# A hybrid state-space block on eight cores: v and the pooling mixer ahead of u, half of the output projection beside the last state rounds

## The chip, the cores and the metric

One Trainium2 chip, all eight cores, one launch. Each core computes 64 of the 512 positions (its "own" rows) and reads every weight itself; nothing is exchanged between the cores. The time is that of the slowest core, in microseconds.

## The reference

x is 512 x 2048, float32. What is computed, cut to what matters:

```
h = RMSNorm(x);  [u | v] = h @ w_in                      # 2048 -> 1024 + 1024
y_ssm:  64 groups of 16 channels drive a 64-dim complex diagonal state each,
        bu = B_bar u;  s_t = lam_bar s_(t-1) + bu_t;  y = Re(C s) + D u
        g = gelu(y);  y_ssm = g * sigmoid(g @ w_glu + b_glu)
y_pool: v in 4 channel groups, mean over the last 2/4/8/16 positions minus the token,
        a 256 x 256 map for each group, bias, scale
x = x + [y_ssm | y_pool] @ w_out
x = x + (silu(h2 @ w_gate) * (h2 @ w_up)) @ w_down       # h2 = RMSNorm(x), D_FF = 5632
out = RMSNorm(x)
```

lam_bar, B_bar and the powers of lam_bar are worked out on the chip from the parameters.

## The kernel before

All weights come as 169 tiles of 1 MB (128 x 2048 float32), in the order of a list, tile_stream. TensorE takes the tiles in that order; the SP queue issues their loads in the same order, each when the place that it goes to is free. The places ("raw" slots, 8 KB of each partition) are a plan written down as constants; many lie in memory that something else uses first: the normalised input H, x, or the arrays of the state mixer. load(n) (the waits are at line 390, the DMA at line 432) waits until the tile that had the slot is used.

**u.** A core needs the states of all positions in front of its own, so u is computed for 512 positions, v only for 80 (64 own and 16 in front). u is computed in float32r with both factors split in a high and a low part: u = H_hi W_hi + H_hi W_lo + H_lo W_hi (lines 1343 to 1345), 48 matmuls of 512 columns for a tile. ScalarE makes the high parts ("hi", line 474, and x_hi, line 477) and VectorE the low ones in place ("lo", line 794, and x_lo, line 800); the low parts of tiles 1, 2 and 4 are made by GpSimd. The first four u tiles (half 0, kq 0 to 3) give 512 of the channels, the second four the others. v uses the weights as they are (line 1356). Row norms: ScalarE squares x, GpSimd sums the squares (line 740), a matmul ("rstd") sums over the partitions; the factor is applied when u and v leave PSUM.

**States.** Four rounds of 16 groups. For each round a table of powers of lam_bar (lam_table: round 0 by VectorE inside powers_and_table and last_of_table, rounds 1 to 3 by GpSimd) is transposed by TensorE ("lamTr", "lamTi", copied out by ScalarE); "Z" multiplies it with U of the positions in front; "ut", "bu" make the input of the own positions; VectorE rotates ("rot", with a phase table), adds the state in front ("front"), scans and rotates back ("own"), "C" multiplies with the C matrix, "y" and "gelu" finish it. "C" of round 3 (C3) is the last; the vector add behind it empties its bank ("C emptied"), and waits such as wait_emptied(sp, LAST_C) stand for that. output_products and output_blocks make the C matrix on GpSimd.

These small steps stand among the tiles on TensorE's queue at places written by hand: place(n, s, job) puts a job behind step s of tile n (a u tile has 16 steps of three matmuls, an other tile up to four). ScalarE, VectorE and GpSimd each have an order written by hand as well. Every engine runs its own order and waits on semaphores.

**Behind the states.** w_glu (4 tiles), the sigmoid, the output projection (16 tiles, rows 8 to 15 with the pooled half first), then 11 blocks of the feed-forward part with 12 tiles each (4 gate, 4 up, 4 down).

The stream before: 8 u, 8 v, glu, pool, 3 glu, out 8 to 15, out 0 to 7, feed-forward from tile 37 on.

## Time and profile before

| | |
|---|---|
| median of 3 runs | 687.37 us (687.29 to 696.49) |
| the profiled execution | 687.77 us |
| its span, slowest core (core 3) | 686.2 us |
| spans of the cores | 675.9 to 686.2 us |
| DMA, whole span | 185.97 MB, mean 271 GB/s |
| busy: TensorE / VectorE / ScalarE / GpSimd | 480.6 / 197.5 / 77.5 / 138.4 us |

The span is the time from the first to the last instruction of one core in one profiled execution; the run's own time is 1.6 us longer. Busy times are sums over one engine; they say how much an engine did, not what the end waited for. "Idle before <-releaser" is the time in which an engine had nothing to do ahead of an instruction, and what ended it.

### The profile page before, as it was taken

What the parts mean: (1) busy time and instruction counts of PE and PEld (TensorE: products, weight loads), DVE (VectorE), ACT (ScalarE), POOL (GpSimd) and SP (SyncE); (2) the same over time, 40 slices, a digit from 0 to 9 for tenths busy, and PEclk for the clock granted to TensorE, in tenths of its full rate; (3) what the DMA queues carried; (4) which work ended last, traced back from release to release, by engine and by line L of the source; (5) the groups of instructions that cost most, each with busy time, mean ns of one, the idle gap of its engine ahead of it and who ended that gap; (6) DMA issues with size and microseconds to landing.
All of it is one profiled execution on the core that took longest, in us unless ns stands there. A gap on an engine that the chain in (4) does not pass through costs nothing.

```text
span 686.2 us, 8082 instructions; the slowest of 8 cores (675.9 to 686.2 us)
## 1 busy us (share of the span) xinstructions
PE 480.6 (70%) x3080; PEld 284.4 (41%) x3080; DVE 197.5 (29%) x355; ACT 77.5 (11%) x124; POOL 138.4 (20%) x151
## 2 busy tenths in 40 slices
PE   1980869989998998667565666666665656666563
PEld 1870657867553634442333333242423233232321
DVE  4898987798388202000000000000000000000001
ACT  4560140211310201100000000000000000000002
POOL 0594739798850000000000000000000000000000
PEclk9995786999999999999999999999999999999998
DMA  8902010446996999999999999999999999999981
GB/s 250 329 26 82 11 62 1 184 123 182 273 332 191 288 327 335 351 350 343 317 347 343 346 342 326 344 344 347 343 340 339 333 347 342 340 336 341 344 298 42
DMA packets 26117, 185.97 MB, mean 271 GB/s; under 512 B 2912, under 2 KB 2912, under 8 KB 3936
## 3 DMA queue, kind: packets, MB, share of 16 engines
q1 hardware_dynamic: 26080, 185.46, 80.9%
q8 instruction: 25, 0.41, 0.2%
q14 instruction: 12, 0.10, 0.1%
HBM read 184.93 MB, written 0.52 MB: 270 GB/s over the span
## 4 chain that ended last, share of the span: by engine, by line
SPq 54%; DVE 13%; DMA 12%; PE 11%; issue 5%; POOL 4%; ACT 1%; DVEq 0%; POOLq 0%; ACTq 0%
SPq L432 53%; DMA raw<-weights 10%; PE ps L1356 2%; PE ps L1343 2%; PE ps L1266 2%; DMA xs<-xT 2%; POOL lam L663 1%; PE ps L1344 1%; PE ps L1345 1%; DVE lam_tmp_dve L652 1%; POOL lam L651 1%; DVE par L784 1%; DVE ZZ L780 1%; DVE par L780 1%; DVE par L789 1%
## 5 line engine op out<-in xcount | busy, mean ns | idle before, releaser
L1223 PE MATMUL ps<-raw,H 128*64 128x256 f32 x1408 | 171.4, 384 | 101.4 <-DMA raw<-weights 101.4
L1223 PEld LDWEIGHTS ps<-raw,H 128*64 128x64 f32 x1408 | 111.0, 136 | 164.7 <-issue 141.8
L1223 PE MATMUL ps<-raw,F 128*64 128x512 f32 x352 | 86.4, 609 | 46.4 <-DMA raw<-weights 46.4
L1147 DVE SCALAR_TENSOR_TENSOR fr<-ps,fin,sl 128x256 f32<-128x256 f32 x11 | 5.3, 483 | 377.1 <-PE ps L1223 377.1
L765 POOL TENSOR_TENSOR gres<-res_row,gfin 128x512 f32<-128x512 f32 x1 | 1.3, 1272 | 477.4 <-DVE res_row L1204 477.4
L1343 PE MATMUL ps<-w_hi,H_hi 128*128 128x512 f32 x128 | 56.2, 439 | 35.5 <-DVE w_lo L794 20.0
L1223 PEld LDWEIGHTS ps<-raw,F 128*64 128x64 f32 x352 | 25.3, 137 | 96.0 <-issue 96.0
L1344 PE MATMUL ps<-w_lo,H_hi 128*128 128x512 f32 x128 | 53.8, 420 | 0.0
L1345 PE MATMUL ps<-w_hi,H_lo 128*128 128x512 f32 x128 | 53.4, 417 | 0.0
L1343 PEld LDWEIGHTS ps<-w_hi,H_hi 128*128 128x128 f32 x128 | 26.1, 204 | 42.4 <-issue 36.5
L1356 PE MATMUL ps<-raw,xg 128*80 128x512 f32 x64 | 31.6, 623 | 0.0
L1345 PEld LDWEIGHTS ps<-w_hi,H_lo 128*128 128x128 f32 x128 | 26.3, 206 | 6.1
L1344 PEld LDWEIGHTS ps<-w_lo,H_hi 128*128 128x128 f32 x128 | 26.3, 206 | 4.7
L579 ACT COPY F<-ps 128x256 f32<-128x256 f32 x11 | 4.1, 372 | 201.2 <-PE ps L1230 201.2
L663 POOL TENSOR_TENSOR lam<-lam,lam_tmp_pool 128x512 f32<-128x512 f32 (+5 forms) x24 | 24.1, 1004 | 3.4
L572 ACT ACTIVATE sl<-ps,fin 128x256 f32<-128x256 f32 x11 | 5.2, 474 | 171.7 <-PE ps L1223 171.7
L1266 PEld LDWEIGHTS ps<-u_ownT,bb 32*128 32x128 f32 x128 | 17.6, 209 | 10.8 <-issue 10.8
L740 POOL TENSOR_TENSOR sqsum<-sqsum,sqb 128x512 f32<-128x512 f32 x15 | 21.3, 1419 | 1.9
L652 POOL TENSOR_TENSOR lam_tmp_pool<-lam,powers_signed 128x512 f32<-128x512 f32 (+5 forms) x24 | 21.1, 881 | 0.0
L1266 PE MATMUL ps<-u_ownT,bb 32*128 32x64 f32 x128 | 19.9, 300 | 0.8 <-ACT u_ownT L532 0.8
L651 POOL TENSOR_TENSOR lam<-lam,powers 128x512 f32<-128x512 f32 (+5 forms) x24 | 19.3, 806 | 3.4
L732 POOL TENSOR_TENSOR w_lo<-raw,w_hi 128x2048 fp32r<-128x2048 f32 x3 | 14.2, 4736 | 24.6 <-ACT w_hi L474 24.4
(175 smaller groups left out, 443.5 us busy)
## 6 DMA issues: line engine op xcount, KB each, us to landing
raw<-weights SPq DMA_DIRECT2D x169, 1024.0 KB, 33.5
xs<-xT SPq DMA_DIRECT2D x3, 1024.0 KB, 18.4
bb<-blocks SPq DMA_DIRECT2D x1, 1536.0 KB, 27.5
xs<-xT SPq DMA_DIRECT2D x2, 512.0 KB, 10.8
c_in<-c_in SPq DMA_DIRECT2D x1, 512.0 KB, 4.0
x_rows<-x_own SPq DMA_DIRECT2D x1, 512.0 KB, 14.4
gfin<-norm_final SPq DMA_DIRECT2D x2, 256.0 KB, 15.3
out_rows<-res_row SPq DMA_DIRECT2D x2, 256.0 KB, 2.2
```

What stands on the lines that cost most here:

```text
L432: sp.dma_start(raw[RAW_SLOT[n]][:, :], weights[n]).then_inc(raw_full[RAW_SLOT[n]], 16)
L651: step(eng.tensor_tensor(dst, lam[:, :, ks, src], one_bc(lp, i, 0, r, n)[:, :, ks, :], mult))
L652: step(eng.tensor_tensor(t, lam[:, ::-1, ks, src], power_bc(lps, i, r, n)[:, :, ks, :], mult))
L663: last = eng.tensor_tensor(dst, dst, t, add)
L732: nc.gpsimd.tensor_tensor(w_lo[RAW_SLOT[n]][:, :], raw[RAW_SLOT[n]][:, :], w_hi[HI_SLOT[n]][:, :].bitcast(f32), sub).then_inc(lo_pool, 1)
L740: nc.gpsimd.tensor_tensor(sqsum[:, :], sqsum[:, :], sqb[k % len(sqb)][:, :], add).then_inc(sq_added, 1)
L1223: ins = mm(ps[OWN * h:OWN * h + OWN, bank, at_:at_ + n], stationary, moving[:, n * h:n * h + n], start=first, stop=last)
L1266: ins = mm(ps[:, 6 + c, OWN * k:OWN * k + OWN], bb[rows, o + P * n:o + P * n + P], u_ownT[rows, n, :], start=True, stop=True)
L1343: mm(o, H_hi[:, kt, ts_], hi[:, cols], start=kt == 0, stop=False)
L1344: mm(o, H_hi[:, kt, ts_], lo[:, cols], start=False, stop=False)
L1345: ins = mm(o, H_lo[:, kt, ts_], hi[:, cols], start=False, stop=kt == KT - 1)
L1356: ins = mm(ps[0:VT, a, :], xg[:, kt, :], raw[RAW_SLOT[n]][:, NW * s:NW * s + NW], start=kt == 0, stop=kt == KT - 1)
```

## The change

The stream becomes: 8 v, u(0,0), pool, u(0,1) to u(0,3), u(1,0) to u(1,3), out 8 to 15, 4 glu, out 0 to 7, feed-forward. By number: v 0 to 7, u00 is 8, pool 9, u01 to u03 are 10 to 12, u10 to u13 are 13 to 16, out 8 to 15 are 17 to 24, glu 25 to 28, out 0 to 7 are 29 to 36.

- v takes its input from a small array of its own, x_near (80 columns, 0.66 MB), with its own row norm ("near" and "vr"), and its own banks.
- x goes to the place of H_lo, and slots 3 to 5 and 16 to 19 lie where x was. There are 20 slots in place of 19. The list RAW_SLOT is written out. The loads of tiles 38 to 44, into the arrays of the state mixer, wait for C3 or the last gelu.
- All low parts of weights are made by VectorE. VectorE computes the parameters, all powers and the first lam table ahead of the first u tile.
- ScalarE squares each quarter of x right behind its high part. There are three square buffers in place of four, so square k waits for sum k - 3, and x_lo(k) waits for square k.
- GpSimd makes output_products, sums 1 to 3, output_blocks, sums 4 to 11, lam table 1, sums 12 to 15, then the rest.
- The order of the small steps among the tiles is new; output tiles 17 to 24 stand among the steps of rounds 2 and 3.
- x_own is loaded into res_row; inverse_root's counts go up by one, as there is one more root.

The core of the diff:

```diff
 def tile_stream():
-    t = [("u", half, kq) for half in range(2) for kq in range(4)]
-    t += [("v", half, kq) for half in range(2) for kq in range(4)]
-    t += [("glu", 0, 0), ("pool", 0, 0), ("glu", 1, 0)] + [("glu", half, 1) for half in range(2)]
-    t += [("out", kt, 0) for kt in (*range(8, 16), *range(8))]
+    t = [("v", half, kq) for half in range(2) for kq in range(4)]
+    t += [("u", 0, 0), ("pool", 0, 0)] + [("u", 0, kq) for kq in range(1, 4)]
+    t += [("u", 1, kq) for kq in range(4)] + [("out", kt, 0) for kt in range(8, 16)]
+    t += [("glu", half, kq) for kq in range(2) for half in range(2)]
+    t += [("out", kt, 0) for kt in range(8)]
...
+U_TILES = [n for n in range(TILES) if split(n)]
+NEAR_DONE = AT["v", 1, 3]
+LAST_FRONT = AT["u", 0, 3]
+GLU = AT["glu", 0, 0]
+OLD, H_SLOTS, HI_SLOTS, SSM_SLOTS = (0, 1, 2), range(6, 14), (14, 15), (3, 4, 16, 17, 18, 19, 5)
+RAW_SLOT = [0, 1, 2, 3, 4, 5, 0, 1, 2, 3, 4, 5, 3, 0, 1, 2, 6, 10, 0, 7, 11, 1, 8, 12, 2,
+            6, 9, 13, 14, 15, 10, 0, 7, 11, 1, 8, 12, 2, *SSM_SLOTS]
+SLOTS = 20
+RAW_SLOT += [RAW_SLOT[-SLOTS + k % SLOTS] for k in range(TILES - len(RAW_SLOT))]
+RAW_BEFORE = [max((m for m in range(n) if RAW_SLOT[m] == RAW_SLOT[n]), default=None) for n in range(TILES)]
+FIRST_SSM = RAW_SLOT.index(16)
...
-def lo_by_pool(n):
-    return n in (1, 2, 4)
...
-    raw_at = [R_RAW + 8 * KB * i for i in range(3)] + [R_H + (24 + 8 * i) * KB for i in range(4)] + \
-        [R_X + (52 + 8 * i) * KB for i in range(3)] + [R_H + 8 * KB * i for i in range(2)] + \
-        [R_HI, R_H + 16 * KB, R_HI + 8 * KB, R_H + 56 * KB] + [R_X + 8 * KB * i for i in range(3)]
+    raw_at = [R_RAW + 8 * KB * i for i in range(3)] + [R_X, R_X + 8 * KB, R_X + 24 * KB] + \
+        [R_H + 8 * KB * i for i in range(8)] + [R_HI, R_HI + 8 * KB] + \
+        [R_X + 8 * KB * i for i in (2, 6, 7, 8)]
...
-        place(3, 3, ("rstd", 0))
-        place(3, 14, ("lamTr", 0))
-        place(3, 15, ("lamTi", 0))
-        place(4, 3, ("ut", 0))
-        place_bu(0, (4, 6), (4, 7), (4, 8), (4, 9))
-        place(4, 11, ("Z", 0))
-        place(5, 1, ("lamTr", 1))
-        place(5, 5, ("lamTi", 1))
-        place_bu(1, (5, 8), (5, 9), (5, 10), (5, 11))
-        place(5, 13, ("Z", 1))
-        place(6, 13, ("lamTr", 2))
-        place(7, 1, ("C", 0))
-        place(7, 5, ("lamTi", 2))
-        place(7, 15, ("C", 1), ("ut", 1))
-        place_bu(2, (8, 1), (8, 2), (8, 3), (9, 0))
-        place(9, 1, ("Z", 2))
-        place(9, 3, ("lamTr", 3))
-        place(10, 1, ("lamTi", 3))
-        place_bu(3, (10, 3), (11, 0), (11, 1), (11, 2))
-        place(11, 3, ("Z", 3))
-        place(14, 0, ("C", 2))
-        place(16, 1, ("pmat", 0))
-        place(16, 3, ("C", 3))
-        place(18, 2, ("jpool", 0))
-        place(22, 1, ("jglu", 0))
+        place(1, 3, ("vr", 0))
+        place(8, 3, ("pmat", 0))
+        place(10, 1, ("jpool", 0))
+        place(10, 5, ("lamTr", 0))
+        place(10, 9, ("lamTi", 0))
+        place(12, 9, ("rstd", 0))
+        place(13, 4, ("ut", 0))
+        place_bu(0, (13, 7), (13, 8), (13, 9), (13, 10))
+        place(13, 12, ("Z", 0))
+        place(14, 1, ("lamTr", 1))
+        place(14, 5, ("lamTi", 1))
+        place_bu(1, (14, 8), (14, 9), (14, 10), (14, 11))
+        place(14, 13, ("Z", 1))
+        place(15, 13, ("lamTr", 2))
+        place(16, 1, ("C", 0))
+        place(16, 5, ("lamTi", 2))
+        place(16, 15, ("C", 1), ("ut", 1))
+        place_bu(2, (16, 15), (16, 15), (16, 15), (16, 15))
+        place(16, 15, ("Z", 2))
+        place(18, 3, ("lamTr", 3), ("lamTi", 3))
+        place_bu(3, (19, 3), (19, 3), (20, 1), (20, 3))
+        place(21, 3, ("Z", 3))
+        place(22, 3, ("C", 2))
+        place(26, 3, ("C", 3))
+        place(28, 3, ("jglu", 0))
...
+                slot = RAW_SLOT[n]
+                if RAW_BEFORE[n] is not None:
                     wait_tile(sp, RAW_BEFORE[n])
-                elif RAW_SLOT[n] in RAW_AFTER:
-                    wait_tile(sp, RAW_AFTER[RAW_SLOT[n]])
-                    sp.wait_ge(xg_rdy, 1)
-                elif RAW_SLOT[n] in RAW_AFTER_SSM:
-                    wait_emptied(sp, LAST_C)
-                sp.dma_start(raw[RAW_SLOT[n]][:, :], weights[n]).then_inc(raw_full[RAW_SLOT[n]], 16)
+                elif slot in H_SLOTS:
+                    wait_tile(sp, AT["u", 1, (slot - 6) % 4])
+                elif slot in HI_SLOTS:
+                    wait_tile(sp, AT["u", 1, 3])
+                if slot in SSM_SLOTS and FIRST_SSM - 2 <= n < FIRST_SSM - 2 + len(SSM_SLOTS):
+                    if slot == 5:
+                        sp.wait_ge(g_rdy, ROUNDS)
+                    else:
+                        wait_emptied(sp, LAST_C)
+                sp.dma_start(raw[slot][:, :], weights[n]).then_inc(raw_full[slot], 16)
             def load_x(q):
                 sp.dma_start(xs[:, 4 * q:4 * q + 4, :], xT[q]).then_inc(x_full[q], 16)
             sp.dma_start(cs[:, :], small).then_inc(cs_full, 16)
-            load(0)
-            for k, full in ((0, x_first_full), (2, x_full[0])):
-                sp.dma_start(xs[:, k:k + 2, :], xT[0, :, k:k + 2]).then_inc(full, 16)
-            load(1)
+            sp.dma_start(xn[:, :, :], x_near).then_inc(xn_full, 16)
+            for n in range(6):
+                load(n)
+            sp.dma_start(c_in[:, :, :, :], c_raw_in).then_inc(c_full, 16)
+            load(6)
+            load_x(0)
+            load(7)
+            load(8)
+            load(9)
             load_x(1)
+            load(10)
             load_x(2)
-            load(2)
+            load(11)
             load_x(3)
+            load(12)
+            load(13)
+            wait_aux(sp, ("jpool", 0))
+            sp.wait_ge(cf_rdy, 2)
             sp.dma_start(bb[:, :], blocks).then_inc(bb_full, 16)
-            load(3)
-            sp.wait_ge(h_lo, KT)
-            sp.wait_ge(squared, KT)
-            sp.dma_start(c_in[:, :, :, :], c_raw_in).then_inc(c_full, 16)
-            for n in range(4, TILES):
+            for n in range(14, TILES):
+                if n == FIRST_SSM:
+                    wait_tile(sp, AT["out", 15, 0])
+                    sp.dma_start(res_row[:, :, :], x_own).then_inc(xo_full, 16)
                 load(n)
-                if n == LATE_IN_XG + 2:
-                    sp.dma_start(x_rows[:, :, :], x_own).then_inc(xo_full, 16)
+                if n == FIRST_SSM + 6:
...
+            def x_square(k):
+                if k > len(sqb):
+                    act.wait_ge(sq_added, k - len(sqb))
+                if k == len(sqb):
+                    act.wait_ge(c_folded, 1)
+                dst = sqb[(k - 1) % len(sqb)] if k else sqsum
+                nc.scalar.activation(dst[:, :], xs[:, k, :], ACT.Square).then_inc(squared, 1)
+            def x_parts(q):
+                x_hi(q)
+                for k in range(4 * q, 4 * q + 4):
+                    x_square(k)
...
+            small_act("near sq", 0)
             small_act("trig", 0)
-            x_hi(2)
-            hi(2)
-            x_hi(3)
-            x_square(4, 13)
-            hi(3)
-            x_square(13, KT)
-            hi(4)
+            small_act("near root", 0)
+            small_act("v", 0)
+            x_parts(0)
+            act.wait_ge(raw_full[RAW_SLOT[U_TILES[0]]], 16 * RAW_USE[U_TILES[0]])
+            for k in range(4):
+                first_hi(k)
+            small_act("v", 1)
+            x_parts(1)
+            small_act("pl", 0)
+            hi(U_TILES[1])
+            small_act("pm", 0)
+            small_act("lamTr", 0)
+            small_act("lamTi", 0)
+            x_parts(2)
+            hi(U_TILES[2])
+            x_parts(3)
+            hi(U_TILES[3])
+            hi(U_TILES[4])
             small_act("root", 0)
-            for n in range(4, 10):
-                if 4 < n < U_DONE:
-                    hi(n)
-                for kind, r in acts.get(n, ()):
-                    small_act(kind, r)
+            small_act("u", 0)
+            small_act("ut", 0)
+            hi(U_TILES[5])
+            small_act("lamTr", 1)
+            small_act("lamTi", 1)
+            hi(U_TILES[6])
+            hi(U_TILES[7])
+            small_act("lamTr", 2)
+            small_act("gelu", 0)
+            small_act("lamTi", 2)
+            small_act("u", 1)
+            small_act("ut", 1)
+            small_act("gelu", 1)
+            small_act("lamTr", 3)
+            small_act("lamTi", 3)
+            small_act("gelu", 2)
+            small_act("gelu", 3)
...
-            lo(1)
-            add_squares(1, 4)
-            lo(2)
-            add_squares(4, 8)
-            add_squares(8, KT)
+                    nc.gpsimd.tensor_tensor(sqsum[:, :], sqsum[:, :], sqb[(k - 1) % len(sqb)][:, :], add) \
+                        .then_inc(sq_added, 1)
             gp.wait_ge(factor_rdy, 1)
             gp.wait_ge(c_full, 16)
             output_products(nc.gpsimd, step, settle)
-            lo(4)
+            nc.gpsimd.memset(cft[:, 0, 0:1], 0.0).then_inc(c_folded, 1)
+            add_squares(1, 4)
+            wait_tile(gp, NEAR_DONE)
+            output_blocks(nc.gpsimd, gp, step, settle)
+            add_squares(4, 12)
             gp.wait_ge(powers_rdy, 1)
             for r in range(1, ROUNDS):
                 wait_aux(gp, ("lamTi", r - 1))
                 lam_table(nc.gpsimd, step, settle, lam_tmp[1], r)
                 if r == 1:
-                    output_blocks(nc.gpsimd, gp, step, settle)
+                    add_squares(12, KT)
...
+            dve.wait_ge(cs_full, 16)
+            dve.wait_ge(xn_full, 16)
+            nc.vector.tensor_tensor(xg[:, :, :], xn[:, :, :], gain.unsqueeze(2).to_broadcast([P, KT, VT]), mult) \
+                .then_inc(xg_rdy, 1)
             parameters_step()
+            near_sums()
+            parameters_until_phase()
+            near_mean_square()
+            parameters_after_phase(near_root)
+            powers_and_table(0, 6)
+            last_of_table()
+            last_powers()
+            n = U_TILES[0]
             for k in range(5):
                 if k < 4:
                     cols = slice(NW * k, NW * k + NW)
                     dve.wait_ge(*((hi_part, k + 1) if k < 3 else (hi_done, 1)))
-                    nc.vector.tensor_tensor(w_lo[RAW_SLOT[0]][:, cols], raw[RAW_SLOT[0]][:, cols],
-                                            w_hi[HI_SLOT[0]][:, cols].bitcast(f32), sub) \
+                    nc.vector.tensor_tensor(w_lo[RAW_SLOT[n]][:, cols], raw[RAW_SLOT[n]][:, cols],
+                                            w_hi[HI_SLOT[n]][:, cols].bitcast(f32), sub) \
                         .then_inc(lo_part if k < 3 else lo_dve, 1)
                 if k:
                     x_lo(k - 1, k)
-            parameters_until_phase()
-            x_lo(7, 8)
-            parameters_after_phase()
-            powers_and_table(0, 4)
-            lo(3)
-            powers_and_table(4, 6)
-            token_mean()
-            last_of_table()
-            token_rstd()
-            dve.wait_ge(squared, KT)
-            dve.wait_ge(h_lo, KT)
-            nc.vector.memset(U[0:OWN, U_INDEX[3], :], 0.0).then_inc(u_cleared, 1)
-            last_powers()
+            x_lo(4, 8)
+            lo(U_TILES[1])
+            small_dve("pmx", 0)
             phase_table(nc.vector, step, settle, ph_tmp[0], 0, 2 * RK)
             dve.wait_ge(ph_rdy, 1)
-            lo(5)
-            small_dve("xg", 0)
+            x_lo(8, 12)
+            lo(U_TILES[2])
+            x_lo(12, 16)
+            lo(U_TILES[3])
+            lo(U_TILES[4])
+            token_mean()
+            token_rstd()
+            wait_tile(dve, LAST_FRONT)
+            nc.vector.memset(U[0:OWN, U_INDEX[3], :], 0.0).then_inc(u_cleared, 1)
+            lo(U_TILES[5])
             small_dve("skip", 0)
             small_dve("rot", 0)
             small_dve("front", 0)
-            lo(6)
+            lo(U_TILES[6])
             dve.wait_ge(cf_rdy, 2)
             small_dve("own", 0)
+            lo(U_TILES[7])
             small_dve("rot", 1)
-            lo(7)
             small_dve("front", 1)
-            for n in (7, 8):
-                for kind, r in dves.get(n, ()):
-                    small_dve(kind, r)
+            small_dve("own", 1)
+            small_dve("y", 0)
+            small_dve("y", 1)
+            small_dve("skip", 1)
+            small_dve("rot", 2)
+            small_dve("front", 2)
+            small_dve("own", 2)
+            small_dve("rot", 3)
+            small_dve("front", 3)
+            small_dve("y", 2)
+            small_dve("own", 3)
+            small_dve("y", 3)
```

## Rows read from the trace of the kernel before

**Rows 1.** The page, slices: mean GB/s of the DMA in 40 slices of 17.2 us.

```profile
GB/s 250 329 26 82 11 62 1 184 123 182 273 332 191 288 327 335 351 350 343 317 347 343 346 342 326 344 344 347 343 340 339 333 347 342 340 336 341 344 298 42
```

**Rows 2.** Timeline of TensorE: start us, length us, engine, line, operation, tiles, count [idle before <-releaser].

```profile
14.15 0.76 PE L1343 MATMUL ps<-w_hi,H_hi 128*128 128x512 f32 x1 [14.15 <-DVE H_lo L800]
...
38.13 0.39 PE L1345 MATMUL ps<-w_hi,H_lo 128*128 128x512 f32 x1
...
71.01 0.76 PE L1343 MATMUL ps<-w_hi,H_hi 128*128 128x512 f32 x1 [20.02 <-DVE w_lo L794]
...
94.71 0.48 PE L1343 MATMUL ps<-w_hi,H_hi 128*128 128x512 f32 x1
...
226.07 0.69 PE L1288 MATMUL ps<-SS,cf 128*32 128x64 f32 x32
...
272.08 1.95 PE L1223 MATMUL ps<-raw,H 128*64 128x256 f32 x16 [1.22 <-DMA raw<-weights]
...
674.76 1.94 PE L1223 MATMUL ps<-raw,F 128*64 128x512 f32 x8 [0.52 <-DMA raw<-weights]
```

**Rows 3.** Waits of the SP queue: total us, times, longest.

```profile
SPq L390 <- PE ps L1345: 124.6, 6, 30.1
```

**Rows 4.** The loads of the weights: time from issue to landing.

```profile
DMA to landing us min/median/max: 5.5/33.5/39.1
```

**Rows 5.** Timeline of VectorE.

```profile
4.79 0.18 DVE L786 TENSOR_SCALAR par<-consts 128x32 f32<-128x32 f32 x1 [4.79 <-DMA consts<-small]
...
8.40 0.18 DVE L842 COPY par<-pari 128x32 f32<-128x32 f32 x1
...
39.54 0.74 DVE L800 SCALAR_TENSOR_TENSOR H_lo<-xs,consts,H_hi 128x512 fp32r<-128x512 f32 x1
...
58.54 0.07 DVE L640 MEMSET lam<- 128x8 f32 x1
...
67.81 2.94 DVE L794 TENSOR_TENSOR w_lo<-raw,w_hi 128x2048 fp32r<-128x2048 f32 x1 [0.17 <-DVE powers_signed L924]
...
85.02 0.28 DVE L780 TENSOR_TENSOR powers<-powers 128x128 f32<-128x128 f32 x1
...
89.41 0.69 DVE L911 TENSOR_TENSOR lam<-lam,lam_tmp_dve 128x512 f32<-128x512 f32 x1
...
182.75 0.69 DVE L780 TENSOR_TENSOR ZZ<-ps,ph 128x512 f32<-128x512 f32 x1 [4.79 <-PE ps L1266]
```

**Rows 6.** Timeline of GpSimd.

```profile
39.52 18.13 POOL L740 TENSOR_TENSOR sqsum<-sqsum,sqb 128x512 f32<-128x512 f32 x12
...
66.53 1.06 POOL L695 TENSOR_TENSOR cfo<-c_in,par 128x512 f32<-128x512 f32 x1 [8.88 <-DMA c_in<-c_in]
...
75.95 1.67 POOL L705 TENSOR_SCALAR cfo<-cfo 128x512 f32<-128x512 f32 x1 [0.17 <-POOL cfo L703]
...
95.38 0.23 POOL L651 TENSOR_TENSOR lam<-lam,powers 128x16 f32<-128x16 f32 x1
...
119.53 1.30 POOL L663 TENSOR_TENSOR lam<-lam,lam_tmp_pool 128x512 f32<-128x512 f32 x1
...
169.64 0.40 POOL L651 TENSOR_TENSOR lam<-lam,powers 128x16 f32<-128x16 f32 x1
...
186.18 1.53 POOL L663 TENSOR_TENSOR lam<-lam,lam_tmp_pool 128x512 f32<-128x512 f32 x1
```

**Rows 7.** Groups of instructions by line, shapes apart: busy us, mean ns | idle before.

```profile
L474 ACT CAST w_hi<-raw 128x2048 fp32r<-128x2048 f32 x7 | 13.3, 1905 | 30.8 <-DMA raw<-weights 19.6 <-PE ps L1345 11.2
...
L477 ACT ACTIVATE H_hi<-xs,consts 128x512 fp32r<-128x512 f32 x16 | 10.4, 714 | 1.8 <-DMA xs<-xT 1.8
...
L1368 PE MATMUL ps<-raw,PL 128*64 128x256 f32 x16 | 2.0, 388 | 0.0
...
L1356 PE MATMUL ps<-raw,xg 128*80 128x512 f32 x64 | 31.6, 623 | 0.0
```

**Rows 8.** Timeline of TensorE: one transposition of lam.

```profile
126.59 1.03 PE L1245 MATMUL ps<-consts,lam 128*128 128x128 f32 x8
```

More of the change, by code:

```diff
@@ L925, in signed, with parameters_after_phase @@
                 settle()
[L927 to L928 removed]
+            def parameters_after_phase(between):
+                exp_parts(v_[4], v_[0], v_[1], v_[2])
+                between()
                 tt(v_[11], v_[2], v_[0], mult)
```

262 lines of the change are left out of this document (116 added, 146 removed).

## The prediction

> **What bounds the kernel now.** I read the slices of the page first, above all the line of bytes per second. From slice 14 on the DMA moves 317 to 351 GB/s almost without a break, and in the first thirteen slices it has holes down to 1 GB/s [rows 1]. Then the matmuls of the feed-forward part: tile 39 starts at 272.08 and tile 168 at 674.76, both released by their own load [rows 2]. That is 129 tiles in 402.7 us, 3.12 us a tile, and it is transfer alone. So there are two stretches: one up to the last output matmuls of the states, C3 at 226.07 [rows 2], which a chain of compute sets, and one behind it which the bytes still missing set. In the first, the SP queue waits 124.6 us for u tiles to be used up [rows 3]: memory is full, not the bus. The price of everything is then: a tile that is loaded before C3 saves 3.12 us behind it; a microsecond by which C3 slips costs one.
>
> **The loads.** Before, tile 39 lands at 272.1, 46 us after C3. After, the slot list lets tiles 0 to 37 be issued before C3, as they wait only for v, u and output tiles that TensorE has used by then; tiles 38 to 43 wait for C3 emptied, 44 for the last gelu. Tile 38 thus lands at C3 + 1.0 (matmuls 0.7 and the vector add 0.3) + 5.5 (the shortest landing of a tile [rows 4]), and the rest follows: 130 tiles x 3.12 = 405.9, x_own and the final gain 3.1 (0.5 MB each), and from the last landing to the end what it is now, 686.2 - 674.8 = 11.4. So end = C3 + 426.9. Between C3 and the first gate tile all that is needed is in memory, and with 20 slots in turn no load waits for a use: after C3 come eleven loads (38 to 48) at once, 34 us of transfer, and tile 29, which frees the slot of 49, is used some 12 us after C3. With C3 where it is the kernel would end at 653. It breaks even at C3 = 259.3. All depends on where C3 goes.
>
> **Step A, VectorE up to factor_rdy.** It starts when the constants and x_near are in. The constants alone are in at 4.79 [rows 5], the first slice moves 250 GB/s [rows 1]; 1.03 MB take until 7.7. Then xg 1.9 (1280 elements, from 2.94 for 2048 [rows 5]); parameters_step 3.8 (4.79 to 8.58 [rows 5]); the sums of x_near 1.5; parameters_until_phase, 13 dependent steps at about 0.28, 3.6; near_mean_square waits for "vr" behind the second v tile, some 2; exp_parts again 3.8, the root 1.4, the rest of parameters_after_phase about 5. End about 32. GpSimd does nothing here, as it waits for factor_rdy itself, so these are undisturbed durations.
>
> **Step B, VectorE up to the first w_lo.** Now the whole power and table work stands ahead of the first u tile: powers_and_table(0, 6), last_of_table, last_powers. Undisturbed: four doublings 58.54 to 67.81 less two x_lo (1.3) and a disturbed last copy, 7; the next two, with twice and four times the elements, 5.3; last_of_table 85.02 to 90.1, 5.0; last_powers 1.5. Together 18.8 [rows 5]. But in just that time GpSimd has output_products (66.53 to 77.62, 11.1 [rows 6]), three square sums, output_blocks (a memset and two copies of 1024 elements, some 4) and four more sums: 26 us without a gap. Before, while it summed twelve squares in 18.1 us [rows 6], VectorE came from 39.54 to 58.54 [rows 5] with work that undisturbed takes 6.5 to 7.5, some 38% of its speed; during output_products, with longer instructions, about 45%. At 38 to 45% the 26 us hold 11 of the 18.8 us; the other 8 to 9 follow. VectorE is free at 67. Without any disturbance it were 51: these are the ends, and I take 67, by the rows in which the same instructions met the same sums. The Trainium skill, page SBUF — State Buffer, section Who interferes with whom, says that a VectorE instruction with two SBUF inputs and a GpSimd instruction that reads SBUF exclude each other for their whole length; by that the two durations nearly add and VectorE is free at 71, four later. Two quarters of w_lo and an H_lo bring the first u matmul to S = 69 (before: 14.15). v and its pooling, on TensorE from 11 to 43, hide under this and cost nothing; were that cover gone, v is 64 matmuls, up to 31.6 [rows 7].
>
> **Step C, from S to the first tile of the second half.** Tile u00 starts at half clock like the first before (two tiles in 24.4 us [rows 2], of which the second is 10.9): 13.4, pool 2.0 and the pooling matrices, with as many matmuls, 2.0 [rows 7]: u01 starts at S + 17.4. Ten blocks of it (6.8), jpool 0.7 and both lam transpositions (1.0 each at full clock [rows 8]) bring "lamTi 0" at S + 27. Here stands what I think decides. ScalarE has x_parts(2) behind the copy of lamTi 0; GpSimd adds squares 8 to 11 behind them and then goes into lam_table(1); only behind that table does it add square 12; and the ring of three buffers makes ScalarE's square 15 wait for that very sum. Behind square 15 on ScalarE's queue stand hi of u03 and of u10, and x_lo(15) on VectorE waits for it too. So: copy 1.1, four H_hi 2.6 [rows 7], four sums 6.0, lam_table 18.1 (169.64 to 187.71, the least disturbed; the first one took 95.38 to 120.83, 25.5 [rows 6]; VectorE has little to do here, so I take the lower), sum 1.4, square 0.6, hi 1.9 [rows 7], w_lo 2.9 [rows 5]. u03 starts at S + 62, although u02 ended near S + 49. u03 itself: 71.01 to 94.71 before [rows 2], less a stall of 4.8 and two lam transpositions of 3.3, 15.6 with the row sums in it; 1 for the copies of the rows. u10 starts at S + 78 = 147; before 94.71 [rows 2]. The SP queue adds nothing: tile 12 waits for pool used (S + 17.4) and is in 6 us later.
>
> **Step D, from u10 to C3.** Before 94.71 to 226.07, 131.4 [rows 2]. The small steps stand at nearly the same places in the four u tiles, and the GpSimd chain behind lamTi 1 is unchanged. The v matmuls between the parts of "bu 2" go, so the rotation that began at 182.75 [rows 5] begins 3 earlier; from there on VectorE is busy up to C3 in either kernel, and the eight output tiles (1.7 each) that now stand among those rounds lie beside it. 128.4. C3 = 147 + 128.4 = 275.4.
>
> **The sum.** 275.4 + 426.9 = 702.3 of span against 686.2: 16.1 more. The profiled run took 687.8 with a span of 686.2 and the median of the runs is 687.4, so I put the change on the median: 703. The twelve tiles of lead gain 34, the later C3 takes 49.
>
> **Rivals.**
> (1) VectorE isn't held up by GpSimd in step B: the two mostly miss each other, as VectorE's instructions of 0.2 us can lie in the gaps. For it: GpSimd has a settle between most steps. Against it: [rows 5, 6], where just such instructions took two and a half times as long. VectorE free at 51, C3 at 259.4, end at 686.3, 687: not slower. This decides from C3 = 259 down, that is from 16 us less than my sum.
> (2) The second half is faster than before: GpSimd has its first table behind it, and TensorE, with u tiles on end, holds its full clock, where it went through part of u10 at half clock. Up to 8 less: 695.
> (3) lam_table(1) is disturbed like the first one before, 25.5 in place of 18.1: 711.
> (4) The two engines exclude each other completely in step B. GpSimd's steps of 512 elements last 1.06 undisturbed [rows 6], which makes some 20 of its 26 us its own; they add in full to the 18.8: VectorE free at 71, four later, 707.
> (5) The change doesn't do what it says: tiles 30 to 37 wait for output tiles 17 to 24, and these stand behind the third lam table and the waits of the last rounds on TensorE's queue. If those eight aren't in by C3, 8 x 3.12 = 25 more: 728. Against it: TensorE is done with tile 24 some 6 us before C3.
>
> **How the numbers follow.** Forecast 0.50 (696 to 710 around 703), rivals 0.15, 0.15, 0.10, 0.05, 0.05. What this kernel's measurement can tell from no change is 2%, 13.7 us: faster is below 673.6, slower above 701.1. Slower: 0.30 of my forecast's half, and rivals 3, 4 and 5: 0.50. Within: the other 0.20, rival 2, and rival 1 but for 0.03: 0.47. Faster, if rivals 1 and 2 come together and more than I price: 0.03. The range leaves out rival 5 above and the rare case below: 686 to 716.
>
> **What would show it.** First u matmul at 69 (rival 1: 53); u03's first matmul waiting about 12 us for w_lo, which waits for hi, which waits for the sum of square 12; u10 at 147; C3 at 275; a DMA hole just before C3 and none behind it; tile 38 landing at C3 + 6.5. I am wrong if C3 is below 259, or if the tile after tile 37 lands much later than C3 + 7.

## The result, and the profile after

The changed kernel takes **710.62 us** (median of 4 runs, 710.32 to 711.83) against 687.29 of the kernel before on the same chip: a ratio of **1.0355**, 95% interval 1.0323 to 1.0388, slower. The forecast was 703, slower than 2%, in a range of 686 to 716. The time is in the range, 8 above the middle, and just outside the band of 696 to 710 to which the prediction gave half of its chance. Some executions of each kernel are slow ones, a few per cent longer at a lower granted clock on one die, and the measured times and ratios below leave them out.

The page's slices of the changed kernel (17.7 us each), the line that answers to [rows 1]:

```profile
GB/s 257 332 341 106 15 313 0 0 1 127 53 295 274 148 275 174 306 316 346 343 344 320 341 343 346 343 324 340 347 343 342 313 335 341 347 341 340 324 343 90
```

Counted from nought, slices 6 to 8 (106 to 160 us) hold nothing, and the unbroken stretch over 300 GB/s begins at slice 16 (284 us), where it began at slice 14 (241 us) in [rows 1]. The timeline of TensorE (start us, length us, engine, line, operation, tiles, count, and in brackets the idle time before and its releaser) gives the stages, to be laid beside [rows 2]:

```profile
11.66 1.97 PE L1390 MATMUL ps<-raw,xg 128*80 128x512 f32 x2 [11.66 <-DMA raw<-weights]
...
68.74 0.77 PE L1379 MATMUL ps<-w_hi,H_hi 128*128 128x512 f32 x1 [26.82 <-DVE H_lo L806]
...
94.50 1.03 PE L1281 MATMUL ps<-consts,lam 128*128 128x128 f32 x8
...
109.50 0.76 PE L1379 MATMUL ps<-w_hi,H_hi 128*128 128x512 f32 x1 [9.88 <-DVE w_lo L799]
...
134.20 0.77 PE L1379 MATMUL ps<-w_hi,H_hi 128*128 128x512 f32 x1 [10.82 <-DVE w_lo L799]
...
150.24 0.47 PE L1379 MATMUL ps<-w_hi,H_hi 128*128 128x512 f32 x1 [1.65 <-ACT U L501]
...
278.47 0.69 PE L1324 MATMUL ps<-SS,cf 128*32 128x64 f32 x32 [1.59 <-DVE SS L1081]
...
697.68 1.94 PE L1257 MATMUL ps<-raw,F 128*64 128x512 f32 x8 [0.51 <-DMA raw<-weights]
```

Read the idle times in brackets in order: 26.8 us for H_lo before the first u tile, which starts at 68.7 (forecast 69), 9.9 before u tile 2, 10.8 before u tile 3 (forecast 12), and 1.7 before u10, which starts at 150.2 (forecast 147). C3 starts at 278.5 (forecast 275.4). From C3 to the end of the span, 709.1, are 430.6 us; before they were 686.2 - 226.1 = 460.1 [rows 2]. So the difference of the two profiled spans, 22.9 us, is 52.4 of a later C3 less 29.5 given back behind it.

The timelines of VectorE and then GpSimd from factor_rdy on (same columns), beside [rows 5, 6]:

```profile
31.35 1.18 DVE L786 TENSOR_TENSOR powers<-powers 128x128 f32<-128x128 f32 x1
32.45 1.14 DVE L786 TENSOR_TENSOR power_tmp<-powers,powers_signed 128x128 f32<-128x128 f32 x1
...
65.08 0.28 DVE L786 TENSOR_TENSOR power_tmp<-powers,powers_signed 128x128 f32<-128x128 f32 x1
...
66.64 1.29 DVE L1181 TENSOR_TENSOR w_lo<-raw,w_hi 128x512 fp32r<-128x512 f32 x2 [0.17 <-DVE power_tmp L921]
...
106.94 2.31 DVE L799 TENSOR_TENSOR w_lo<-raw,w_hi 128x2048 fp32r<-128x2048 f32 x1
...
129.53 1.13 DVE L806 SCALAR_TENSOR_TENSOR H_lo<-xs,consts,H_hi 128x512 fp32r<-128x512 f32 x1 [18.29 <-ACT sqb L479]
```

```profile
31.32 1.06 POOL L707 TENSOR_TENSOR cfo<-c_in,par 128x512 f32<-128x512 f32 x1 [30.62 <-DVE par L967]
32.33 1.11 POOL L708 TENSOR_TENSOR cft<-c_in,par 128x512 f32<-128x512 f32 x1
...
40.47 4.15 POOL L746 TENSOR_TENSOR sqsum<-sqsum,sqb 128x512 f32<-128x512 f32 x3
...
100.17 6.29 POOL L746 TENSOR_TENSOR sqsum<-sqsum,sqb 128x512 f32<-128x512 f32 x4 [43.37 <-ACT sqb L479]
...
107.06 2.27 POOL L664 TENSOR_TENSOR lam_tmp_pool<-lam,powers_signed 128x16 f32<-128x16 f32 x1
...
126.22 1.26 POOL L675 TENSOR_TENSOR lam<-lam,lam_tmp_pool 128x512 f32<-128x512 f32 x1
127.44 7.63 POOL L746 TENSOR_TENSOR sqsum<-sqsum,sqb 128x512 f32<-128x512 f32 x4
```

Two things are seen here. The same VectorE instruction, one 128x128 product of the powers, takes 1.14 us at 32.45, where a GpSimd product of 1.11 us runs, and 0.28 at 65.08, where GpSimd is idle. And the wait of 18.3 us at 129.53 hangs on ScalarE's square 15, which hangs on the sum at 127.44, which stands behind the whole second lam table (106.4 to 127.5). ScalarE's timeline closes the chain:

```profile
128.80 0.63 ACT L479 ACTIVATE sqb<-xs 128x512 f32<-128x512 f32 x1 [20.82 <-POOL sqsum L746]
129.33 3.68 ACT L463 CAST w_hi<-raw 128x2048 fp32r<-128x2048 f32 x2
```

The rows by stage (stretch in us, length, busy time of TensorE, its weight load, VectorE, ScalarE and GpSimd, mean granted clock, share of the DMA, GB/s):

```profile
0.00:68.70 68.70, 30.26 (x66) 10.24 (x66) 50.39 (x150) 17.33 (x28) 21.71 (x22) 0.84 0.81 267
68.70:134.20 65.50, 44.76 (x197) 35.77 (x197) 33.17 (x43) 19.80 (x26) 30.87 (x34) 0.79 0.28 89
134.20:150.20 16.00, 14.39 (x56) 11.50 (x56) 4.51 (x8) 1.00 (x3) 0.87 (x1) 0.84 0.00 0
150.20:278.50 128.30, 112.88 (x834) 83.07 (x836) 86.97 (x132) 20.18 (x30) 63.88 (x92) 0.86 0.51 177
278.50:348.00 69.50, 63.63 (x428) 33.93 (x428) 6.35 (x15) 8.72 (x15) 0.00 (x0) 0.86 0.98 319
348.00:697.00 349.00, 224.42 (x1492) 116.41 (x1490) 4.35 (x9) 7.62 (x18) 0.00 (x0) 0.99 0.99 335
```

The fifth row is one that was forecast wrongly in size: TensorE has all tiles it needs (its first wait for a load behind C3 is at 348.5), but the bus moves 319 GB/s there and not the 335 of the row below. (335 - 319) / 335 x 69.5 = 3.3 us of what the stage behind C3 is longer than forecast (430.6 against 426.9).

The SP queue (total us, times, longest) waits as long for the u tiles as in [rows 3], but mostly in one stretch:

```profile
SPq L372 <- PE ps L1381: 124.8, 4, 80.5
...
SPq L372 <- PE ps L1257: 49.0, 8, 21.6
...
SPq L365 <- DVE y_sb L1096: 5.8, 1, 5.8
```

Its total for u tiles is 124.8 us (124.6 before), now with one stretch of 80.5. The wait for C3 emptied (y_sb) is 5.8 us only, so the tiles up to 37 were issued ahead of the end of C3, as forecast.

### The profile page after: what moved, and what is told of

It reads as the page before. It is cut to its first block, busy times and chain, and to the rows that moved or that the text cites. A ratio compares the mean times of both kernels' runs of the same rounds, so it can differ in the third digit from the quotient of the medians.

```text
span 709.1 us, 8115 instructions; the slowest of 8 cores (701.3 to 709.1 us)
## 1 busy us (share of the span) xinstructions
PE 493.0 (70%) x3080; PEld 292.0 (41%) x3080; DVE 188.8 (27%) x364; ACT 78.3 (11%) x126; POOL 118.6 (17%) x149
## 4 chain that ended last, share of the span: by engine, by line
SPq 47%; PE 20%; DVE 15%; DMA 6%; issue 5%; POOL 3%; ACT 2%; DVEq 0%; POOLq 0%; ACTq 0%
SPq L414 47%; DMA raw<-weights 6%; PE ps L1257 5%; PE ps L1379 3%; PE ps L1381 3%; PE ps L1380 3%; PE ps L1302 2%; DVE hT L786 2%; DVE powers L786 2%; DVE ZZ L786 1%; PE ps L1390 1%; POOL lam_tmp_pool L664 1%; DVE ZZ L1072 1%; DVE hA L786 1%; DVE lam L663 1%
## 5 line engine op out<-in xcount | busy, mean ns | idle before, releaser
L1257 PE MATMUL ps<-raw,H 128*64 128x256 f32 x1408 | 174.0, 392 | 80.1 <-DMA raw<-weights 80.1
L1257 PE MATMUL ps<-raw,F 128*64 128x512 f32 x352 | 88.8, 625 | 45.0 <-DMA raw<-weights 45.0
L1379 PE MATMUL ps<-w_hi,H_hi 128*128 128x512 f32 x128 | 56.7, 443 | 49.3 <-DVE H_lo L806 26.8
L1390 PE MATMUL ps<-raw,xg 128*80 128x512 f32 x64 | 30.3, 633 | 11.7 <-DMA raw<-weights 11.7
L675 POOL TENSOR_TENSOR lam<-lam,lam_tmp_pool 128x512 f32<-128x512 f32 (+5 forms) x24 | 26.0, 1082 | 3.4
L1302 PE MATMUL ps<-u_ownT,bb 32*128 32x64 f32 x128 | 21.8, 321 | 1.7 <-ACT u_ownT L532 1.1
L799 DVE TENSOR_TENSOR w_lo<-raw,w_hi 128x2048 fp32r<-128x2048 f32 x7 | 17.4, 2494 | 20.9 <-ACT w_hi L463 20.9
L1302 PEld LDWEIGHTS ps<-u_ownT,bb 32*128 32x128 f32 x128 | 19.5, 229 | 8.0 <-issue 8.0
L1390 PEld LDWEIGHTS ps<-raw,xg 128*80 128x80 f32 x64 | 10.0, 161 | 30.3 <-issue 30.3
L806 DVE SCALAR_TENSOR_TENSOR H_lo<-xs,consts,H_hi 128x512 fp32r<-128x512 f32 x16 | 15.4, 1015 | 18.5 <-ACT sqb L479 18.3
## 6 DMA issues: line engine op xcount, KB each, us to landing
bb<-blocks SPq DMA_DIRECT2D x1, 1536.0 KB, 12.9
```

The lines of the kernel that those rows point to most:

```text
L675: last = eng.tensor_tensor(dst, dst, t, add)
L799: nc.vector.tensor_tensor(w_lo[RAW_SLOT[n]][:, :], raw[RAW_SLOT[n]][:, :], w_hi[HI_SLOT[n]][:, :].bitcast(f32), sub).then_inc(lo_dve, 1)
L806: nc.vector.scalar_tensor_tensor(out=H_lo[:, k, :], in0=xs[:, k, :], scalar=gain[:, k:k + 1], in1=H_hi[:, k, :].bitcast(f32), op0=mult, op ...
L1257: ins = mm(ps[OWN * h:OWN * h + OWN, bank, at_:at_ + n], stationary, moving[:, n * h:n * h + n], start=first, stop=last)
L1302: ins = mm(ps[:, 6 + c, OWN * k:OWN * k + OWN], bb[rows, o + P * n:o + P * n + P], u_ownT[rows, n, :], start=True, stop=True)
L1379: mm(o, H_hi[:, kt, ts_], hi[:, cols], start=kt == 0, stop=False)
```

## The experiments

The theory in one line: end = C3 + a constant; C3 is late because VectorE's powers stand ahead of the u tiles and run beside GpSimd, and because u tile 3 waits for a sum that stands behind GpSimd's second lam table. The main rivals: that GpSimd doesn't hold VectorE up, and that the later tiles aren't loaded ahead of C3. All ratios are to the kernel before on the same chip, with their 95% interval. "After" is 1.0355. The kernel before took 686.4 to 691.3 us on the chips used, so microseconds of two runs on different chips compare to about 4 us, and ratios are the safer guide. The same holds inside one execution: C3 of the changed kernel starts at 277.9 to 279.4 on four of its cores, and of number 4, in which nothing ahead of C3 was touched, at 277.6 to 281.5.

**1. GpSimd's sums ahead of its second lam table** (undoes the second wait alone).

```
-            add_squares(4, 12)
+            add_squares(4, KT)
             gp.wait_ge(powers_rdy, 1)
             for r in range(1, ROUNDS):
                 wait_aux(gp, ("lamTi", r - 1))
                 lam_table(nc.gpsimd, step, settle, lam_tmp[1], r)
-                if r == 1:
-                    add_squares(12, KT)
-                else:
+                if r > 1:
```

> Only GpSimd's order differs from the changed kernel: square sums 12 to 15 stand ahead of lam table 1. My theory (u03 is held by the sum of square 12 behind that table): u03 starts where u02 ends, at 123.4 instead of 134.2, so u10 and C3 come 10.8 us earlier and the kernel takes 700 (710.6 - 10.8), 1.018 of before. Rival (something else holds u03, such as its load or the low parts on VectorE, or the later lam table 1 gives it back in the second half): 708 to 711.

Measured: 700.83 us, **1.0153** (1.0113 to 1.0193). The wait ahead of u tile 3 is gone, u10 starts at 136.9 instead of 150.2, and C3:

```profile
268.88 1.04 PE L1322 MATMUL ps<-SS,cf 128*32 128x64 f32 x32 [2.89 <-DVE SS L1079]
```

C3 + 430.2 = 699.1, the span. 13.3 us gained at u10 (10.8 expected), 9.6 at C3, 10.0 in the span: the second wait is real, and here the end follows C3 one for one.

**2. The first u tile ahead of the powers** (undoes the first wait alone): VectorE's table and powers are cut in pieces between its w_lo and H_lo.

```
-            powers_and_table(0, 6)
-            last_of_table()
-            last_powers()
+            powers_and_table(0, 2)
             ... w_lo and H_lo of u tile 0, in pieces ...
+            powers_and_table(2, 4)
             x_lo(4, 8)
             lo(U_TILES[1])
+            powers_and_table(4, 6)
             small_dve("pmx", 0)
+            last_of_table()
+            last_powers()
             phase_table(nc.vector, step, settle, ph_tmp[0], 0, 2 * RK)
```

> Only VectorE's order differs from the changed kernel: the first u tile's low parts stand behind the second doubling of the powers, not behind all of them. Theory (VectorE's list ahead of u sets the start of u): first u matmul at 44 instead of 68.7, TensorE then waits for the lam table, lamTi 0 at about 74 instead of 94.5, u10 and C3 some 20 us earlier, 690. Rival (the chain over the lam table, the squares and lam table 1 keeps its length from its own start, as VectorE's work is only moved): 10 us or less, 700 or more.

Measured: 702.94 us, **1.0184** (1.0145 to 1.0222). The first u matmul comes at 46.3, 22.4 us earlier, but u10 at 137.3, only 12.9 earlier. TensorE now waits 7.3 us inside u tile 1 for the last lam instruction, which ends at 76.0 where it ended at 65.0, so the transposition lamTi 0 comes at 82.2 (94.5 in the changed kernel), and all that hangs on them, the sum of square 12 and u tile 3, keeps its distance: the wait ahead of u tile 3 is 11.4 us. C3 comes at 271.6, and the span is 8.9 us shorter. The rest of the 22.4 had only moved to another wait. My theory (690) missed; the rival (the chain keeps its length, 700 or more) fits.

**3. Both together.**

> Both reorderings together. If they act on the same chain one behind the other they add: 20 + 11 = 31 us less, 680 (0.989 of before). If the second half of u then finds its lam table 1 late, as it now begins behind four more sums, some of it is given back: 685 to 690.

Measured: 686.51 us against 691.3 of the kernel before, **0.9932** (0.9891 to 0.9972). The two repairs take back all that the change had lost, and a little more. The full sum of both gains (680) did not come; the time is in the second range, 685 to 690. C3:

```profile
255.20 0.69 PE L1324 MATMUL ps<-SS,cf 128*32 128x64 f32 x32 [1.74 <-DVE SS L1079]
```

255.2 + 427.7 = 682.9, the span. The forecast's break-even of C3 = 259.3 is borne out: 4 us under it, and the span is 3.3 under the 686.2 of before. Number 8 comes closer still: its C3 is at 258.2 and its span 686.0.

**4. Tiles 30 to 37 held back until C3** (takes away the lead only, 8 of the 12 tiles).

```
+                if 30 <= n < FIRST_SSM - 2:
+                    wait_emptied(sp, LAST_C)
```

> The changed kernel, but the loads of tiles 30 to 37 wait for C3 emptied. C3 stays at 278.5. If a tile of lead is worth its 3.12 us of transfer: 8 x 3.12 = 25 us more, 735 (1.070 of before). If the lead is hidden anyway, because the output projection behind C3 needs TensorE for 27 us in which the loads run: under 5 us more, 715 or less.

Measured: 737.27 us, **1.0674** (1.0635 to 1.0713). The SP queue's wait for C3 emptied grows from 5.8 to 40.4 us, in the waits of the SP queue:

```profile
SPq L365 <- DVE y_sb L1098: 40.4, 1, 40.4
```

C3 is at 281.0 and the end of the span at 736.5: C3 + 455.5 in place of C3 + 430.6. 24.9 us for 8 tiles is 3.11 us a tile, the price that [rows 2] gave (3.12). The ratios say a little less: 1.0674 - 1.0355 is 3.2% of 687, some 22 us, with an uncertainty of some 3.5 us from the two intervals. So in the changed kernel these eight are in, or nearly in, by C3: rival 5 of the prediction is ruled out, and its price was right within that uncertainty.

**5. Without the output products** (takes away GpSimd's work beside the powers).

```
-            output_products(nc.gpsimd, step, settle)
 ...
-                eng.tensor_copy(cf[rows, :, :, cols], cfo[rows, :, :, :]).then_inc(cf_rdy, 1)
+                eng.memset(cf[rows, 0, 0:1, cols], 0.0).then_inc(cf_rdy, 1)
```

> The changed kernel with GpSimd's seven instructions of the output products and its two copies into the C matrix left out, so the C matrix stays zero and the outputs lack the C contribution; nothing else differs. It takes away about 9 us of the GpSimd work that runs beside VectorE's powers. Theory (in stage B VectorE is held up by GpSimd's running instructions, 16.7 us lost in the changed kernel): VectorE ends its powers some 7 to 10 us earlier (57 to 60 instead of 66.5), the first u matmul comes at 59 to 62 instead of 68.7, C3 at about 270 instead of 278.5, and the time falls to about 702, ratio to the kernel before about 1.020. Rival (VectorE's powers are slow by themselves or wait for a transfer): powers still end at 66, time stays at 710, ratio 1.035.

Measured: 703.17 us, **1.0206** (1.0174 to 1.0239). VectorE's first w_lo comes at 59.2 instead of 66.6, the first u matmul at 61.3, C3 at 272.4. Nothing on VectorE was touched. The row of the powers' stretch (columns as above) in the changed kernel:

```profile
31.10:66.60 35.50, 10.82 (x25) 3.37 (x23) 32.60 (x68) 12.26 (x21) 21.51 (x18) 0.72 0.76 262
```

and in this one:

```profile
31.10:59.20 28.10, 11.17 (x27) 3.60 (x25) 25.06 (x71) 12.15 (x21) 11.73 (x11) 0.74 0.96 329
```

By the prediction's estimate from [rows 5] the powers need 18.8 us by themselves. By it the changed kernel loses 16.7 us beside 21.5 us of busy GpSimd, this one 9.3 beside 11.7: 0.78 and 0.79 us lost for each microsecond that GpSimd is busy. The two runs alone, without that estimate, give (35.5 - 28.1) / (21.5 - 11.7) = 0.76.

**6. The phase table behind u tile 2 on VectorE** (meant as a null).

```
             small_dve("pmx", 0)
-            phase_table(nc.vector, step, settle, ph_tmp[0], 0, 2 * RK)
-            dve.wait_ge(ph_rdy, 1)
             x_lo(8, 12)
             lo(U_TILES[2])
+            phase_table(nc.vector, step, settle, ph_tmp[0], 0, 2 * RK)
+            dve.wait_ge(ph_rdy, 1)
```

> The changed kernel with VectorE's phase table put behind the lower half of u tile 2 instead of ahead of it. Theory (the third and fourth u tile wait for GpSimd, whose last sums of squares lie behind its second lam table, not for VectorE): u tile 2 starts 3 to 6 us earlier, but u tile 3 still starts at about 134, C3 stays at 277 to 279 and the time at 709 to 711, ratio 1.03 to 1.04. Rival (VectorE's order in stage C sets the time): C3 and the end come 5 us earlier, time 705, ratio 1.027.

Measured: 716.69 us, **1.0420** (1.0365 to 1.0474), its interval overlapping that of the changed kernel. But the trace fits neither theory: C3 comes at 285.2, 6.7 us later. u tile 2 starts no earlier (110.6), since its H_lo waits for ScalarE, and the phase table has moved to where GpSimd makes its lam table. The windows of that table, in the changed kernel and in this one:

```profile
106.40:127.50 21.10, 13.88 (x48) 10.88 (x48) 4.83 (x5) 1.57 (x4) 18.80 (x28) 0.74 0.00 0
```

```profile
108.10:132.50 24.40, 13.97 (x48) 10.98 (x48) 19.60 (x24) 1.58 (x4) 22.10 (x28) 0.71 0.02 6
```

With 19.6 us of VectorE beside it in place of 4.8, the same 28 instructions of GpSimd take 24.4 us and not 21.1, and the phase table itself takes 14.3 instead of 10.1. The two engines slow each other, in both directions. The table began 1.7 us later and lasted 3.3 longer, which puts u tile 3 at 139.2 (134.2). I had priced this null by its queue alone and not by its new neighbour.

**7. ScalarE's x parts ahead of the lamT copies** on top of number 3, with the phase table behind u tile 3 (its core).

```
             hi(U_TILES[1])
+            x_parts(2)
             small_act("pm", 0)
+            x_parts(3)
             small_act("lamTr", 0)
             small_act("lamTi", 0)
-            x_parts(2)
             hi(U_TILES[2])
-            x_parts(3)
 ...
             lo(U_TILES[3])
+            phase_table(nc.vector, step, settle, ph_tmp[0], 0, 2 * RK)
+            dve.wait_ge(ph_rdy, 1)
             lo(U_TILES[4])
             token_mean()
```

> The kernel that has both repairs (GpSimd's sums of squares all ahead of its second lam table, and VectorE's first w_lo pieces among the powers) with two more moves: ScalarE's x parts 2 and 3 ahead of the lamT copies, and VectorE's phase table behind the lower half of u tile 3. Theory (what is left between the u tiles is ScalarE and VectorE work that stands in the wrong order, ahead of H_lo): the u10 matmuls start at 112 to 114 instead of 123.9, C3 at about 243 instead of 255.2, and the time is about 677, ratio about 0.98. Rival (GpSimd's second lam table or the root is late next, so the gain goes into a wait in the state rounds): C3 at 250 or later, time 684 to 689, ratio 0.99. A second rival: the tile loads set the end once C3 is early, and an earlier C3 gives back only about half.

Measured: 692.84 us, **1.0065** (1.0026 to 1.0103), a miss: TensorE waits 7.3 us for U, u10 starts at 126.8 and C3 comes at 262.1, later than in number 3. It also waits 10.1 us for the first lam table, where it waited 7.3 in number 3. So two waits took up what the moves had gained.

**8. The lamT transpositions half a tile later as well** (on top of number 7), with two moves that belong to them: ScalarE's hi of u tile 2 goes ahead of its x part 3 and of the lamT copies, and VectorE's last_of_table and last_powers go behind the lower half of u tile 2.

```
-        place(10, 5, ("lamTr", 0))
-        place(10, 9, ("lamTi", 0))
+        place(11, 5, ("lamTr", 0))
+        place(11, 9, ("lamTi", 0))
...
+            hi(U_TILES[2])
             x_parts(3)
             small_act("lamTr", 0)
             small_act("lamTi", 0)
-            hi(U_TILES[2])
...
-            last_of_table()
-            last_powers()
             x_lo(8, 12)
             lo(U_TILES[2])
+            last_of_table()
+            last_powers()
```

> As the run with x parts early, but the two lamT transpositions stand one half tile later in TensorE's order (behind the first part of u tile 2 instead of in u tile 1), and the last of the first lam table and the last powers lie behind the lower half of u tile 2 on VectorE. Theory (TensorE's first u tiles wait only for VectorE's order): u10 at 105 to 110, C3 at 236 to 241, time about 672, ratio about 0.975. Rival (the lam table of GpSimd, which now starts later, holds the second state round): u10 as early, but C3 at 245 or later and the time 678 to 685, ratio 0.985 to 0.995.

Measured: 687.81 us, **1.0021** (0.9973 to 1.0070), a miss too: u10 at 125.7, C3 at 258.2. The four u tiles do run earlier, the last of them from 100.5. Then TensorE waits, in its list of waits (total, times, longest):

```profile
PE ps L1379 <- ACT U L501: 13.2, 1, 13.2
PE ps L1390 <- DMA raw<-weights: 11.2, 1, 11.2
PE ps L1379 <- DVE w_lo L797: 10.5, 3, 5.7
```

U is scaled with the token mean's root, and VectorE's token mean stood behind the phase table, which here began at 100.2, beside GpSimd's lam table, and ended at 119.8: 19.6 us for 10.1 us of work. The gain had turned into a wait of 13.2 us.

**9. The phase table behind U** (number 8 with this alone).

```
             lo(U_TILES[3])
-            phase_table(nc.vector, step, settle, ph_tmp[0], 0, 2 * RK)
-            dve.wait_ge(ph_rdy, 1)
             lo(U_TILES[4])
             token_mean()
             token_rstd()
             wait_tile(dve, LAST_FRONT)
             nc.vector.memset(U[0:OWN, U_INDEX[3], :], 0.0).then_inc(u_cleared, 1)
+            phase_table(nc.vector, step, settle, ph_tmp[0], 0, 2 * RK)
+            dve.wait_ge(ph_rdy, 1)
```

> As the run with the lamT transpositions later, with one more move: VectorE's phase table stands behind the clearing of U instead of ahead of the token mean. In the run without this move TensorE waited 13.16 us for U, because the token mean stood behind the phase table, which took 19.6 us beside GpSimd's second lam table. Theory (the gain of the earlier u tiles went into that wait, and the phase table is needed only by the first rotation at 142): u10 starts at 112 to 115 instead of 125.7, C3 comes at 244 to 248, and the time is C3 plus 429, about 674 to 678, ratio 0.977 to 0.983. Rival (the phase table, now between U and the first rotation, holds the first state round): u10 as early, but C3 at 252 or later and the time 682 to 688, ratio 0.99 to 1.0.

Measured: 676.83 us, **0.9855** (0.9833 to 0.9876), the best of all, 1.5% under the kernel before and 4.8% under the changed kernel by the two ratios. The timeline of TensorE:

```profile
101.05 0.47 PE L1379 MATMUL ps<-w_hi,H_hi 128*128 128x512 f32 x1 [1.71 <-DVE w_lo L797]
...
114.78 0.47 PE L1379 MATMUL ps<-w_hi,H_hi 128*128 128x512 f32 x1 [1.65 <-ACT U L501]
...
243.38 1.11 PE L1324 MATMUL ps<-SS,cf 128*32 128x64 f32 x32 [4.47 <-DVE SS L1079]
```

The wait of 13.2 is down to 1.7, and the phase table (113.8 to 126.1) is done before the first rotation at 129.2, so the rival of this run is out. u10 and the time lie in the expected ranges, and C3 (243.4) is 0.6 us below its own. But the span is C3 + 431.7 and not C3 + 429: against number 8, C3 comes 14.8 us earlier and the end 10.9. In the 70 us behind C3 the DMA moves 307 GB/s here and 317 in number 8. The time fits in part because these two errors cancel. The ratio is a little above the expected 0.977 to 0.983; these go with a kernel before of 689.8 us, and on this chip it took 686.4.

**10. Number 7 with the phase table behind U**, the transpositions at their old place.

> As the run with x parts early (lamT transpositions at their old place), with VectorE's phase table behind the clearing of U. Theory (two waits stood in a row, one on the order ahead of the u tiles and one on the token mean, and taking away the first alone moves it into the second): u10 starts at 111 to 114 instead of 126.8, C3 at 243 to 248, time 673 to 678, ratio 0.977 to 0.983. Rival (the first rotation waits for the phase table): C3 at 252 or later, time 682 to 688.

Measured: 682.92 us, **0.9947** (0.9933 to 0.9961), a miss: u10 at 120.0 and C3 at 249.8. The wait for U is gone as in number 9, but I had expected u10 at 111 to 114 and overlooked the wait that number 8 had already removed. The timeline of TensorE:

```profile
83.72 1.94 PE L1281 MATMUL ps<-consts,lam 128*128 128x128 f32 x8 [11.00 <-DVE lam L911]
...
95.37 0.47 PE L1379 MATMUL ps<-w_hi,H_hi 128*128 128x512 f32 x1 [1.52 <-DVE w_lo L797]
...
119.98 0.47 PE L1379 MATMUL ps<-w_hi,H_hi 128*128 128x512 f32 x1 [1.65 <-ACT U L501]
```

TensorE stands 11 us for the first lam table in u tile 1. By the medians, number 8 is 5.0 us under number 7 and number 9 is 6.1 under number 10: the later transpositions, with the moves on ScalarE and VectorE that go with them, are worth 5 to 6 us together. What each of them is worth alone was not tested. By the ratios number 9 is 1.7%, some 11 us, under number 8: the phase table's place.

Over nine of the ten kernels, and the changed one, the span is C3 + 427.7 to C3 + 431.9; only number 4, with less loaded ahead, is apart.

## Why the prediction was right, and where its sizes were off

**The bound and the price.** Right. With the same tiles loaded ahead, the end stayed within 427.7 to 431.9 us behind C3 while C3 moved from 243 to 285, so a microsecond of C3 was nearly a microsecond of time; the upper end of that spread belongs to the two earliest C3 (numbers 9 and 10), so the last microseconds gained at C3 came back only in part. Eight tiles of lead were worth 24.9 us (forecast 25). All twelve gained 29.5 us, where the prediction's sum has 460.1 - 426.9 = 33.2 (it writes 34); the later C3 took 52.4 in place of 49.3.

**Step A, VectorE to factor_rdy.** Right: its last instruction is at 30.9 (forecast "about 32").

**Step B, VectorE's powers beside GpSimd.** Right, and shown: free at 66.6 (67), first u matmul at 68.7 (69). Rival 1 (not held up: 51) is excluded by the trace, and number 5 shows the cause: with 9.8 us of GpSimd's busy time taken away, 7.4 come back on VectorE. Rival 4, full exclusion, gave 71; the trace is 4.4 us short of it, and what is lost here is 0.78 of GpSimd's busy time, not all of it. The slowdown read from the rows before was the better guide. The Trainium skill (SBUF — State Buffer, Who interferes with whom) states that a VectorE instruction with two SBUF inputs contends with a GpSimd instruction that reads SBUF, as the port pair that they share is an exclusive lock. Single rows agree in kind (1.14 beside 1.11), the whole stretch only in part (0.78).

**Step C, the wait chain to u10.** The mechanism was right in each link: lamTi 0 at 95.5 (96), then the sums, the lam table, the sum of square 12, square 15, hi, w_lo, u tile 3. The term that was mis-sized is lam_table(1): 18.1 forecast, "the least disturbed", 21.1 measured. That is the size of the 3 us by which u10 is late (150.2 for 147); the small differences of the other links cancel. "VectorE has little to do here" was the failed reason: it had 4.8 us to do, and one 128x16 product of GpSimd took 2.27 us beside the 2.31 us w_lo at 106.9. Number 6 shows the direction, with more VectorE work beside the table making it 24.4. Rival 3 (25.5 for the table, 711 for the time) named this cause, but the table took only 3.0 of its 7.4 us more. That its 711 meets the measured 710.6 is luck: the rest came from behind C3. Number 1, by taking the sum out from behind the table, brought back 13.3 us at u10 and 9.6 at C3, which shows that this wait was one of the two causes. A wait that I had not forecast, 9.9 us ahead of u tile 2, cost nothing here, as u tile 3 had its own chain to wait for.

**Step D, from u10 to C3.** 128.2 us (forecast 128.4). In the other kernels it is 128.6 to 135.3, and 131.9 in number 4, which is the same up to C3, so the exact agreement is partly luck; rival 2 (up to 8 less) appears in none.

**Step E, behind C3.** 430.6 for 426.9. Mis-sized: the rate of the bus just behind C3, 319 GB/s against 335 later, 3.3 us. The trace before had shown the like: 323 GB/s from 240 to 260 us, where TensorE was busy throughout, and 340 from 310 to 650. Why it is lower there was not tested.

So the 7.6 us by which 703 fell short are 3.1 up to C3, with the lam table as their cause, and 3.7 for the last stage; the remaining 0.8 is how a run stands to its span (1.5 here, for 0.7 assumed in putting the change on the median).

## What to carry to other kernels

Where a transfer sets the end, find the instant at which the bus stops being held back, and price a change as (tiles loaded before it) x (time of a tile) less (slip of that instant); here it was 3.1 us a tile against nearly one for one, and both halves must be worked out. A work order on one queue that puts "later" work ahead of the first consumer costs its length stretched by its neighbours: for every queue that it moves past, ask which other engine is busy there (in the powers' stretch, 0.78 us lost per microsecond that the neighbour was busy). And expect the gain of one repair to stop at the next wait in the row: repairs 1 and 2 alone took 10 and 9 us off the span, and of numbers 7 to 10 only number 9 gained on number 3, since each of the others had exposed the next wait.
